# Attention over the scaled latent with a late value projection, keys squared and scaled from alternating banks, 20 weight slots

## The chip, the cores and the metric

The kernel runs on the 8 cores of one Trainium2 chip, each core working on its own 128 of 1024 tokens without talking to the others. The metric is the device time of the slowest core, in microseconds (us). A core has five engines: TensorE multiplies matrices into PSUM (8 banks of 512 fp32 columns), ScalarE, VectorE and GpSimd do elementwise work, and SyncE issues the loads. Each engine does its instructions strictly in the order in which they were written for it, and semaphores join the engines. In the profile TensorE is PE (its weight loads PEld), VectorE DVE, ScalarE ACT, GpSimd POOL, SyncE SP.

## What is computed

One layer: a projection of the normalised tokens, a windowed attention (A), a latent attention over all keys (B), gates, an output projection and a feed-forward part. The change touches attention B:

```python
def mla_attention(c_q, c_kv, k_rope, pos, g_cq, g_ckv, w_uq, w_ukv, g_q, g_k):
    q = (rms_norm(c_q, g_cq) @ w_uq).reshape(Bn, S, B_HEADS, B_QK_DIM)
    kv = (rms_norm(c_kv, g_ckv) @ w_ukv).reshape(Bn, S, B_HEADS, B_NOPE_DIM + B_V_DIM)
    k_nope, v = kv[..., :B_NOPE_DIM], kv[..., B_NOPE_DIM:]
    k = jnp.concatenate([k_nope, k_r], axis=-1)          # k_r: k_rope for every head
    q, k = rms_norm(q, g_q), rms_norm(k, g_k)             # and rope on their last 32 columns
    ...
    s = jnp.einsum('bqhd,bkhd->bhqk', qi, k).astype(jnp.float32) * scale
    p = jax.nn.softmax(s, axis=-1).astype(v.dtype)
    return jnp.einsum('bhqk,bkhd->bqhd', p, v)

merged = gt[:, :, 0] * (y_a @ w_branch_a[l]) + gt[:, :, 1] * (y_b @ w_branch_b[l])
x = x + merged @ w_out[l]
x = x + jnp.square(jax.nn.relu(rms_norm(x, g_mlp[l]) @ w_ff1[l])) @ w_ff2[l]
```

There are 8 heads B, a latent `c_kv` of 128 columns, 64 plain and 32 rotated key columns and 64 value columns a head.

## The kernel before

**Weights.** All weights come in 106 units of 128 x 1024 fp32 values (512 KB). SyncE loads a unit into a slot; ScalarE rounds it to a high part (`split_hi`, L677) into a ring of 4, VectorE computes the low part (`split_lo`, L1330 and L1332) into the slot, and TensorE does three products, high by high, low by high and high by low (L979). Units 0 to 25 go round EARLY_SLOTS slots; later units take the slot that comes free first, among them slots laid over buffers that are no longer used (LATE_SLOTS). SyncE's loads stand in one queue, in which the x tiles and token rows are mixed in; a load that waits holds all that follow. Units 26 to 29 and 30 to 33 are the projections of branch A and B, 34 to 41 the output projection, 42 to 105 the feed-forward part.

**Key loop.** Every core computes keys and values of all 8 tiles of 128 tokens. For tile n, TensorE makes the latent and rotary columns (`z_tile`, L1007), ScalarE copies them to `z_c` (`z_read`), TensorE transposes the latent, ScalarE and VectorE split it in high and low part, and `kv_tile(n)` (L1028) multiplies it with the key half and the value half of `w_ukv`, 3 products of 512 columns each, into banks 4 and 5. ScalarE copies the keys to SBUF and squares them there (`k_square`, L711 and L716); VectorE sums (`key_sum`), GpSimd makes the scale (`key_scales`, ending in `k_scale`), VectorE scales the keys in place (`key_scale`, L1458) and adds the rotated part (`key_rope`), and TensorE transposes them (`key_transpose`). VectorE reads the values from bank 5, times the latent's scale (`v_read`, L1453). GpSimd's `token_scales` makes that latent scale from the token's squares, in seven small instructions a tile that are linked one by one. Into the same loop the gate units, attention A (`scores_a`, `values_a`, the copies `pt_own_read` and `pt_halo_read`), the query's own norms and the gate bias are written by hand, so that each engine has one fixed order.

**Heads.** For head h TensorE transposes the probabilities (8 transposes, L988), does the scores of head h + 2 (L1201), or in the last two heads a unit of branch A, and then the values: 8 full fp32 matmuls (L1217, each two instructions) with the transposed probabilities `pT` against `v_nat`. ScalarE does the exponential (`exp_b`) and half of the copy of `pT` (`pT_read`), VectorE the maximum and the other half.

**Behind the last head.** TensorE does branch unit 28, transposes `yB`, does unit 29 and, once `yBT_lo` is there, branch B from unit 30 on. ScalarE's order behind the last head is `split_hi(30)`, `split_hi(31)`, `yBT_hi`; VectorE's is `split_lo(30)`, `yB`, `gate_a(0)`, `split_lo(31)`, `yBT_lo`.

Of the kernel before, what the change touches and what calls it, by code (L numbers as in the profile page):

```python
# [22 lines left out]
ALU = mybir.AluOpType  # L23
# [46 lines left out]
EARLY_SLOTS = 9  # L70
LATE_SLOTS = 18

QA_SLOTS, K_SLOTS, H_SLOTS = 1, 3, 5
# [27 lines left out]
def build(nc, t):  # L101
    with ExitStack() as ctx:
# [117 lines left out]
        v_at = here()  # L220
        v_nat = place("v_nat", [P, T, B_HEADS * V_DIM])
        mT_hi = place("mT_hi", [P, KD, P], F32R, at=v_at)
        mT_lo = place("mT_lo", [P, KD, P], F32R, at=v_at + 4096)
        x2T_hi = place("x2T_hi", [P, KD, P], F32R, at=v_at + 8192)
        x2T_lo = place("x2T_lo", [P, KD, P], F32R, at=v_at + 12288)
# [3 lines left out]
        uT_lo = place("uT_lo", [P, FF, P], F32R, at=kT_at + 16384)  # L229

# [113 lines left out]
        kr_products = sem("kr_products")  # L344
# [4 lines left out]
        k_copied = sem("k_copied")  # L349
# [3 lines left out]
        v_ready = sem("v_ready")  # L353
# [32 lines left out]
        pT_dve_ready = sem("pT_dve_ready")  # L386
        pv_done = sem("pv_done")
# [276 lines left out]
        def _(act):  # L664
# [21 lines left out]
            def z_read(n):  # L686
# [70 lines left out]
            act.activation(wkv_hi[:, :], wkv_raw[:, :], ACT.Copy, scale=cols[:, G_CKV:G_CKV + 1]).then_inc(wkv_hi_done, 1)  # L757
# [209 lines left out]
        def _(pe):  # L967
# [151 lines left out]
            def first_slot(n):  # L1119
# [13 lines left out]
                elif n == 7:  # L1133
                    pe.wait_ge(v_ready, T)
# [661 lines left out]
```

## Time and profile before

| what | value |
|---|---|
| median of the runs | 265.67 us (265.08 to 265.77) |
| the profiled execution's own time | 265.3 us |
| its span on the slowest core, core 2 | 263.5 us |
| PE, PEld, DVE, ACT, POOL busy | 94%, 78%, 81%, 76%, 28% of the span |
| granted TensorE clock, core 2 | 1.00 of full speed |
| spans of the 8 cores | 259.9 to 263.5 us |

Busy shares are means over stages with different limits: the key loop up to 109 us, the heads to 145, the branches and the output projection to 168, the feed-forward part to 260. An engine that is busy need not be the one that the others wait for; that is read from what stands directly ahead of a start. TensorE's ends are modelled, so that its groups overlap a little in the order-of-time view; the chain of waits gives the pace of a group.

### The profile page before, as it was taken

What the parts mean: (1) busy time and instruction counts of PE and PEld (TensorE: products, weight loads), DVE (VectorE), ACT (ScalarE), POOL (GpSimd) and SP (SyncE); (2) the same over time, 40 slices, a digit from 0 to 9 for tenths busy, and PEclk for the clock granted to TensorE, in tenths of its full rate; (3) what the DMA queues carried; (4) which work ended last, traced back from release to release, by engine and by line L of the source; (5) the groups of instructions that cost most, each with busy time, mean ns of one, the idle gap of its engine ahead of it and who ended that gap; (6) DMA issues with size and microseconds to landing.
All of it is one profiled execution on the core that took longest, in us unless ns stands there. A gap on an engine that the chain in (4) does not pass through costs nothing.

```text
span 263.5 us, 3763 instructions; the slowest of 8 cores (259.9 to 263.5 us)
## 1 busy us (share of the span) xinstructions
PE 247.9 (94%) x1300; PEld 204.9 (78%) x1300; DVE 213.3 (81%) x286; ACT 200.0 (76%) x291; POOL 73.6 (28%) x119
## 2 busy tenths in 40 slices
PE   7798987889999999999999989999999999999994
PEld 6686775678798887579999768788788888888883
DVE  1346986696899699898785999996999898998983
ACT  3265778699798968687758567789999999778760
POOL 3487775599888763000000000000000000000000
PEclk9999999999999999999999999999999999999999
DMA  7999999999939966299022698999999999999202
GB/s 160 289 279 290 321 284 301 345 307 317 361 105 310 359 199 227 81 266 356 24 81 88 203 310 284 287 343 338 332 349 326 323 317 325 348 325 341 111 1 80
DMA packets 19587, 67.80 MB, mean 257 GB/s; under 512 B 2504, under 2 KB 2890, under 8 KB 19438
## 3 DMA queue, kind: packets, MB, share of 16 engines
q1 hardware_dynamic: 19168, 67.43, 79.4%
q0 software_dynamic: 96, 0.12, 0.6%
q8 instruction: 10, 0.16, 0.3%
q14 instruction: 9, 0.07, 0.1%
q10 hardware_dynamic: 304, 0.01, 0.1%
HBM read 67.03 MB, written 0.52 MB: 256 GB/s over the span
## 4 chain that ended last, share of the span: by engine, by line
PE 63%; POOL 9%; DVE 8%; DMA 6%; issue 6%; SPq 4%; ACT 3%; DVEq 0%; POOLq 0%; ACTq 0%
PE PS L979 40%; PE PS L988 7%; DMA raw<-in_wq 6%; PE PS L1217 5%; PE PS L1201 4%; SPq L496 2%; POOL k_scale L553 2%; ACT w_hi L677 2%; DVE w_lo L1330 2%; PE PS L1028 2%; PE PS L1007 2%; DVE w_lo L1332 1%; POOL c_to_x L628 1%; POOL cx_scale L553 1%; PE PS L1098 1%
## 5 line engine op out<-in xcount | busy, mean ns | idle before, releaser
L1332 DVE SCALAR_TENSOR_TENSOR w_lo<-raw,cols,w_hi 128x1024 fp32r<-128x1024 f32 (+1 forms) x57 | 70.7, 1272 | 13.5 <-ACT w_hi L677 13.5
L677 ACT ACTIVATE w_hi<-raw,cols 128x1024 fp32r<-128x1024 f32 (+2 forms) x58 | 64.0, 1129 | 11.6 <-DMA raw<-in_wg 4.9
L1330 DVE TENSOR_TENSOR w_lo<-raw,w_hi 128x1024 fp32r<-128x1024 f32 x48 | 57.5, 1221 | 5.0 <-ACT w_hi L677 2.6
L677 ACT ACTIVATE w_hi<-raw 128x1024 fp32r<-128x1024 f32 x48 | 50.0, 1059 | 10.4 <-PE PS L979 10.4
L1007 PE MATMUL PS<-w_ckv,xT 128*128 128x160 f32 x128 | 21.4, 326 | 2.4 <-DVE w_ckv L1345 2.4
L1007 PEld LDWEIGHTS PS<-w_ckv,xT 128*128 128x128 f32 x128 | 20.0, 211 | 3.1 <-DVE w_ckv L1345 3.1
L979 PE MATMUL PS<-w_lo,x2T_hi 128*128 128x512 f32 x64 | 20.0, 393 | 0.6 <-DVE w_lo L1332 0.6
L979 PE MATMUL PS<-w_hi,x2T_hi 128*128 128x512 f32 x64 | 20.3, 398 | 0.0
L979 PE MATMUL PS<-w_hi,uT_hi 128*128 128x512 f32 x64 | 19.8, 390 | 0.0
L979 PE MATMUL PS<-w_hi,x2T_lo 128*128 128x512 f32 x64 | 19.8, 390 | 0.0
L979 PE MATMUL PS<-w_hi,uT_lo 128*128 128x512 f32 x64 | 19.7, 389 | 0.0
L979 PE MATMUL PS<-w_lo,uT_hi 128*128 128x512 f32 x64 | 19.7, 389 | 0.0
L979 PE MATMUL PS<-w_hi,hT_hi 128*128 128x512 f32 (+1 forms) x56 | 17.8, 411 | 1.4 <-ACT qb_nat L775 1.1
L979 PE MATMUL PS<-w_lo,hT_hi 128*128 128x512 f32 (+1 forms) x56 | 16.8, 390 | 2.0 <-DVE w_lo L1332 1.8
L1217 PEld LDWEIGHTS PS<-v_nat,pT 128*128 128x128 f32 x128 | 15.5, 192 | 1.3 <-ACT pT L892 0.7
L979 PE MATMUL PS<-w_hi,hT_lo 128*128 128x512 f32 (+1 forms) x56 | 15.9, 377 | 0.0
L1217 PE MATMUL PS<-v_nat,pT 128*128 128x64 f32 x128 | 15.3, 272 | 0.0
L979 PEld LDWEIGHTS PS<-w_lo,x2T_hi 128*128 128x128 f32 x64 | 11.8, 188 | 3.8 <-DVE w_lo L1332 1.4
L979 PEld LDWEIGHTS PS<-w_lo,hT_hi 128*128 128x128 f32 x56 | 9.7, 188 | 5.9 <-DVE w_lo L1332 3.7
L885 ACT ACTIVATE probs<-PS,b_bias,qb_scale 128x1024 f32<-128x1024 f32 x8 | 9.7, 1207 | 6.1 <-DVE b_bias L1589 5.8
L979 PEld LDWEIGHTS PS<-w_hi,x2T_lo 128*128 128x128 f32 x64 | 12.0, 188 | 2.6
L979 PEld LDWEIGHTS PS<-w_lo,uT_hi 128*128 128x128 f32 x64 | 12.0, 188 | 2.5
(247 smaller groups left out, 505.1 us busy)
## 6 DMA issues: line engine op xcount, KB each, us to landing
raw<-in_w SPq DMA_DIRECT2D x64, 512.0 KB, 9.0
raw<-in_wg SPq DMA_DIRECT2D x16, 512.0 KB, 13.0
raw<-in_wq SPq DMA_DIRECT2D x8, 512.0 KB, 13.2
x_nat<-in_x_tokens SPq DMA_DIRECT2D x8, 512.0 KB, 11.4
raw<-in_wo SPq DMA_DIRECT2D x8, 512.0 KB, 8.9
xT<-in_x_all SPq DMA_DIRECT2D x7, 512.0 KB, 13.0
raw<-in_wa SPq DMA_DIRECT2D x4, 512.0 KB, 10.6
raw<-in_wb SPq DMA_DIRECT2D x4, 512.0 KB, 4.6
```

Source lines behind the costliest of these rows:

```text
L496: sp.dma_start(raw[s][:, 0:unit_width(u)], unit_source(u)).then_inc(raw_landed[s], 16)
L553: return pool.tensor_tensor(out, in_, minus_half[0:in_.shape[0], 0:in_.shape[1]], ALU.pow)
L677: act.activation(w_hi[u % HI_RING][:, start:w], raw[s][:, start:w], ACT.Copy, scale=1.0 if g is None else g).then_inc(hi_done, 1)
L885: act.activation(probs[h % 2][:, :], pair(s_pair(h)), ACT.Exp, bias=b_bias[:, h:h + 1], scale=qb_scale[:, h:h + 1], accum_out=b_sum[:, h:h ...
L979: ins = pe.matmul(out, sides[low_side], w[:, c], start=first and n == 0, stop=last and n == 2)
L988: ins = pe.transpose(out_of(i), tile, ident[0:k, 0:k])
L1007: ins = pe.matmul(PS[:, z_bank(n), 0:CR], xT[n % 3][:, k, :], w_ckv[:, k, :], start=k == 0, stop=k == KD - 1)
L1028: ins = pe.matmul(out, a, w[:, c], start=i == 0, stop=i == 2)
L1201: ins = pe.matmul(out, q, k[:, c], start=i == 0, stop=i == len(products) - 1)
L1217: ins = pe.matmul(PS[:, 6, h * V_DIM:(h + 1) * V_DIM], pT[h % 2][:, k, :], v_nat[:, k, h * V_DIM:(h + 1) * V_DIM], start=k == 0, stop=k == ...
L1330: dve.tensor_tensor(w_lo[s][:, 0:w], raw[s][:, 0:w], hi, ALU.subtract).then_inc(unit_ready, 1)
L1332: dve.scalar_tensor_tensor(out=w_lo[s][:, 0:w], in0=raw[s][:, 0:w], scalar=g, in1=hi, op0=ALU.mult, op1=ALU.subtract).then_inc(unit_ready, 1)
```

## The change

Attention B now uses that the values are linear in the latent: probabilities times (latent times value weights) is (probabilities times latent) times value weights.

- `kv_tile` computes the keys alone: 3 products of 512 columns, into bank 4 or 5 by turns (`key_bank`). The high and low part of `w_ukv` are made for the key half only (`wk_hi`, `wk_lo`), the value half is scaled in fp32 by VectorE (`wv`).
- ScalarE squares the keys straight from the bank; the copy is gone. VectorE's `key_scale` reads the bank and writes `k_nat`.
- `v_read` becomes `latent_scale`: VectorE scales the 128 latent columns from `z_c` into `c_nat`.
- In a head, `latents_b` multiplies `c_nat` (now the loaded operand) with the 128 columns of `pT`, 8 full fp32 matmuls; ScalarE copies the 128 x 128 result (`pcT_read`), and `values_b` makes one fp32 matmul of 64 columns with `wv`, one head later. `pcT_read(7)` stands on ScalarE ahead of `split_hi(30)`, `values_b(7)` on TensorE behind branch unit 28.
- The room of `v_nat` goes to three more early slots (12); the late ones are 20. `mT` and `x2T` move to the room of `kT`; branch banks 7 and 3 become 3 and 7.
- `rotate_key` signals its three products by a shared step semaphore instead of one of its own.

The core of the diff:

```diff
-EARLY_SLOTS = 9
-LATE_SLOTS = 18
-QA_SLOTS, K_SLOTS, H_SLOTS = 1, 3, 5
+EARLY_SLOTS = 12
+LATE_SLOTS = 20
+QA_SLOTS, K_SLOTS, H_SLOTS = 1, 3, 4
...
-        v_nat = place("v_nat", [P, T, B_HEADS * V_DIM])
+        c_nat = place("c_nat", [P, T, KV_RANK])
+        pcT = [place(f"pcT{i}", [P, P]) for i in range(2)]
...
+        def key_bank(n):
+
+            return 4 + n % 2
...
             def k_square(n):
                 act.wait_ge(kv_done, n + 1)
-                if n >= 2:
-                    act.wait_ge(kT_done, n - 1)
-                act.activation(k_nat[n % 2][:, :, 0:NOPE], PS[:, 4, :].rearrange("p (h c) -> p h c", c=NOPE), ACT.Copy
-                               ).then_inc(k_copied, 1)
                 if n:
                     act.wait_ge(k_summed, n)
-                act.wait_ge(k_copied, n + 1)
-                act.activation(k_sq[:, :, :], k_nat[n % 2][:, :, 0:NOPE], ACT.Square).then_inc(k_squared, 1)
+                act.activation(k_sq[:, :, :], PS[:, key_bank(n), :].rearrange("p (h c) -> p h c", c=NOPE), ACT.Square
+                               ).then_inc(k_squared, 1)
...
-            act.activation(wkv_hi[:, :], wkv_raw[:, :], ACT.Copy, scale=cols[:, G_CKV:G_CKV + 1]).then_inc(wkv_hi_done, 1)
+            act.activation(wk_hi[:, :], wkv_raw[:, 0:HALF], ACT.Copy, scale=cols[:, G_CKV:G_CKV + 1]).then_inc(wkv_hi_done, 1)
...
+            def pcT_read(h):
+                act.wait_ge(pc_done, h + 1)
+                if h >= 2:
+                    act.wait_ge(pv_done, h - 1)
+                act.activation(pcT[h % 2][:, :], PS[:, 7, P * (h % 4):P * (h % 4 + 1)], ACT.Copy).then_inc(pcT_ready, 1)
...
             for h in range(B_HEADS):
                 if h + 1 < B_HEADS:
                     exp_b(h + 1)
+                if h:
+                    pcT_read(h - 1)
                 pT_read(h)
...
+            pcT_read(B_HEADS - 1)
             split_hi(30)
             split_hi(31)
...
-                for c, out in halves(4):
-                    for i, (a, w) in enumerate(((hi, wkv_hi), (hi, wkv_lo), (lo, wkv_hi))):
-                        ins = pe.matmul(out, a, w[:, c], start=i == 0, stop=i == 2)
+                for i, (a, w) in enumerate(((hi, wk_hi), (hi, wk_lo), (lo, wk_hi))):
+                    ins = pe.matmul(PS[:, key_bank(n), :], a, w[:, :], start=i == 0, stop=i == 2)
...
-            def values_b(h):
+            def latents_b(h):
+
                 pe.wait_ge(pT_act_ready, h + 1)
                 pe.wait_ge(pT_dve_ready, h + 1)
+                if h == 0:
+                    pe.wait_ge(c_nat_ready, T)
+                if h >= 4:
+                    pe.wait_ge(pcT_ready, h - 3)
                 for k in range(T):
-                    ins = pe.matmul(PS[:, 6, h * V_DIM:(h + 1) * V_DIM], pT[h % 2][:, k, :],
-                                    v_nat[:, k, h * V_DIM:(h + 1) * V_DIM], start=k == 0, stop=k == T - 1)
-                ins.then_inc(pv_done, 1)
+                    ins = pe.matmul(PS[:, 7, P * (h % 4):P * (h % 4 + 1)], c_nat[:, k, :], pT[h % 2][:, k, :],
+                                    start=k == 0, stop=k == T - 1)
+                ins.then_inc(pc_done, 1)
+
+            def values_b(h):
+
+                pe.wait_ge(pcT_ready, h + 1)
+                if h == 0:
+                    pe.wait_ge(wkv_ready, 2)
+                pe.matmul(PS[:, 6, h * V_DIM:(h + 1) * V_DIM], pcT[h % 2][:, :], wv[:, h * V_DIM:(h + 1) * V_DIM],
+                          start=True, stop=True).then_inc(pv_done, 1)
...
-                values_b(h)
+                if h:
+                    values_b(h - 1)
+                latents_b(h)
             branch_unit(U_A + 2)
+            values_b(B_HEADS - 1)
             pe.wait_ge(yB_ready, 1)
...
-            def v_read(n):
+            def latent_scale(n):
                 dve.wait_ge(c_scale_ready, n + 1)
-                dve.wait_ge(kv_done, n + 1)
-                dve.tensor_scalar(v_nat[:, n, :], PS[:, 5, :], cx_scale[:, n, 0:1], None, ALU.mult).then_inc(v_ready, 1)
+                dve.tensor_scalar(c_nat[:, n, :], z_c[n % 3][:, 0:KV_RANK], cx_scale[:, n, 0:1], None, ALU.mult
+                                  ).then_inc(c_nat_ready, 1)
 
             def key_scale(n):
-                k = k_nat[n % 2][:, :, 0:NOPE]
                 dve.wait_ge(k_scale_ready, n + 1)
-                dve.tensor_tensor(k, k,
+                if n >= 2:
+                    dve.wait_ge(kT_done, n - 1)
+                dve.tensor_tensor(k_nat[n % 2][:, :, 0:NOPE], PS[:, key_bank(n), :].rearrange("p (h c) -> p h c", c=NOPE),
                                   spread(k_scale[:, n, :].rearrange("p (h o) -> p h o", o=1), [P, B_HEADS, NOPE]), ALU.mult
                                   ).then_inc(k_scaled, 1)
```

## Rows read from the trace of the kernel before

**Rows 1.** Windows: length, busy time by engine (instructions), clock, DMA share, GB/s.
```profile
10.00:52.00 42.00, 37.62 (x188) 30.38 (x189) 28.07 (x41) 27.86 (x54) 30.11 (x48) 1.00 1.01 307
52.15:91.10 38.95, 36.99 (x225) 31.53 (x224) 33.01 (x74) 36.10 (x82) 34.32 (x51) 1.00 0.89 291
187.90:260.18 72.28, 72.25 (x330) 59.42 (x329) 64.54 (x55) 59.68 (x58) 0.00 (x0) 1.00 0.81 271
```

**Rows 2.** Order of time, ScalarE, unit 13: start, duration, what [idle before].
```profile
49.87 1.15 ACT L677 ACTIVATE w_hi<-raw,cols 128x1024 fp32r<-128x1024 f32 x1 [1.40 <-DMA raw<-in_wg]
```

**Rows 3.** Order of time, GpSimd, two instructions beside VectorE's of rows 4.
```profile
61.79 1.01 POOL L612 TENSOR_SCALAR kh_ss<-kh_ss,h_eps 64x2 f32<-64x2 f32 x1
...
75.38 0.27 POOL L637 TENSOR_SCALAR k_ms<-k_ss,r_ms 128x8 f32<-128x8 f32 x1 [0.56 <-DVE k_ss L1448]
```

**Rows 4.** Order of time, VectorE, in the key loop.
```profile
61.73 0.69 DVE L1458 TENSOR_TENSOR k_nat<-k_nat,k_scale 128x512 f32<-128x512 f32 x1 [1.89 <-POOL k_scale L553]
...
75.32 1.27 DVE L1492 SCALAR_TENSOR_TENSOR gate<-PS,cx_scale,gate 128x1024 f32<-128x1024 f32 x1
...
88.61 0.68 DVE L1512 COPY pt_halo<-PS 64x512 f32<-64x512 f32 x1
```

**Rows 5.** Waits of TensorE, 66 to 112 us: total, times, longest.
```profile
PE PS L988 <- DVE kva_halo L1424: 0.4, 1, 0.4
```

**Rows 6.** Order of time, TensorE, the two starts behind VectorE.
```profile
76.64 0.73 PE L979 MATMUL PS<-w_hi,hT_hi 128*128 128x512 f32 x2
...
89.43 1.08 PE L1096 MATMUL PS<-kva_own,pt_own 128*128 128x64 f32 x8
```

**Rows 7.** Chain that ended last, pieces in order of time: start, duration, what.
```profile
78.30 1.30 PE PS L1075 x8
...
83.36 2.17 PE PS L1007 x16
...
87.79 1.40 PE PS L1028 x6
...
116.63 0.88 PE PS L988 x8
117.52 1.40 PE PS L1201 x6
118.92 1.73 PE PS L1217 x16
...
144.72 1.43 PE PS L979 x6
146.15 0.45 PE PS L988 x4
```

**Rows 8.** Groups by line: busy us, mean ns of one, idle before.
```profile
L1453 DVE TENSOR_SCALAR v_nat<-PS,cx_scale 128x512 f32<-128x512 f32 x8 | 6.0, 744 | 1.2 <-POOL cx_scale L553 1.2
...
L1351 DVE TENSOR_TENSOR ckvT_lo<-PS,ckvT_hi 128x128 fp32r<-128x128 f32 x8 | 2.2, 280 | 1.3 <-ACT ckvT_hi L705 1.3
...
L705 ACT ACTIVATE ckvT_hi<-PS 128x128 fp32r<-128x128 f32 x8 | 2.1, 265 | 0.3 <-PE PS L988 0.3
```

**Rows 9.** Order of time behind the last head: ScalarE, then VectorE, then TensorE.
```profile
142.13 2.01 ACT L677 ACTIVATE w_hi<-raw 128x1024 fp32r<-128x1024 f32 x2
146.62 0.60 ACT L912 ACTIVATE yBT_hi<-PS 128x512 fp32r<-128x512 f32 x1 [2.48 <-PE PS L988]
...
143.21 1.22 DVE L1330 TENSOR_TENSOR w_lo<-raw,w_hi 128x1024 fp32r<-128x1024 f32 x1 [0.78 <-ACT w_hi L677]
144.76 0.69 DVE L1635 TENSOR_TENSOR yB<-PS,b_rsum 128x512 f32<-128x512 f32 x1 [0.33 <-PE PS L1217]
145.37 0.68 DVE L1629 TENSOR_TENSOR merged<-PS,gate 128x512 f32<-128x512 f32 x1
...
147.25 0.69 DVE L1641 TENSOR_TENSOR yBT_lo<-PS,yBT_hi 128x512 fp32r<-128x512 f32 x1
...
148.00 0.73 PE L979 MATMUL PS<-w_hi,yBT_hi 128*128 128x512 f32 x2
```

More of the change, by code:

```diff
@@ L219, in build @@
         junk = place("junk", [P, CR])
-        v_at = here()
-        v_nat = place("v_nat", [P, T, B_HEADS * V_DIM])
[L222 to L225, printed above, removed]
+        c_nat = place("c_nat", [P, T, KV_RANK])
+        pcT = [place(f"pcT{i}", [P, P]) for i in range(2)]
         kT_at = here()
@@ L229, in build @@
         uT_lo = place("uT_lo", [P, FF, P], F32R, at=kT_at + 16384)
+        mT_hi = place("mT_hi", [P, KD, P], F32R, at=kT_at)
+        mT_lo = place("mT_lo", [P, KD, P], F32R, at=kT_at + 16384)
+        x2T_hi = place("x2T_hi", [P, KD, P], F32R, at=kT_at + 12288)
+        x2T_lo = place("x2T_lo", [P, KD, P], F32R, at=kT_at + 16384 + 12288)
         x_at = here()
@@ L252, in build @@
         hT_lo = place("hT_lo", [P, KD, KEYS], F32R)
-        wkv_hi = place("wkv_hi", [P, W], F32R)
+        wk_hi = place("wk_hi", [P, HALF], F32R)
         wkv_raw_at = here()
         wkv_raw = place("wkv_raw", [P, W])
-        wkv_lo = place("wkv_lo", [P, W], F32R, at=wkv_raw_at)
+        wk_lo = place("wk_lo", [P, HALF], F32R, at=wkv_raw_at)
+        wv = place("wv", [P, HALF], at=wkv_raw_at + 4 * HALF)
         raw_at = []
@@ L343, in build @@
         kr_ready = sem("kr_ready")
-        kr_products = sem("kr_products")
         ckvT_done = sem("ckvT_done")
@@ L348, in build @@
         kv_done = sem("kv_done")
-        k_copied = sem("k_copied")
         k_squared = sem("k_squared")
@@ L352, in build @@
         k_scale_ready = sem("k_scale_ready")
-        v_ready = sem("v_ready")
+        c_nat_ready = sem("c_nat_ready")
         k_scaled = sem("k_scaled")
@@ L386, in build @@
         pT_dve_ready = sem("pT_dve_ready")
+        pc_done = sem("pc_done")
+        pcT_ready = sem("pcT_ready")
         pv_done = sem("pv_done")
@@ L433, in a_bank @@
         def a_bank(c):
-            return 7 if c == 0 else 0
+            return 3 if c == 0 else 0
         def b_bank(c):
-            return 2 + c
+            return 2 if c == 0 else 7
         def splits(n):
@@ L692, in z_read @@
                     act.wait_ge(kr_ready, n - 2)
+                    act.wait_ge(c_nat_ready, n - 2)
                 act.activation(z_c[n % 3][:, :], z, ACT.Copy).then_inc(z_copied, 1)
@@ L1090, in values_a @@
                 else:
-                    pe.wait_ge(k_copied, T)
+                    pe.wait_ge(k_scaled, T - 1)
                 pe.wait_ge(pt_own_ready, n + 1)
@@ L1369, in _ @@
             dve.wait_ge(wkv_hi_done, 1)
-            dve.scalar_tensor_tensor(out=wkv_lo[:, :], in0=wkv_raw[:, :], scalar=cols[:, G_CKV:G_CKV + 1], in1=wkv_hi[:, :],
+            dve.scalar_tensor_tensor(out=wk_lo[:, :], in0=wkv_raw[:, 0:HALF], scalar=cols[:, G_CKV:G_CKV + 1], in1=wk_hi[:, :],
                                      op0=ALU.mult, op1=ALU.subtract).then_inc(wkv_ready, 1)
+            dve.tensor_scalar(wv[:, :], wkv_raw[:, HALF:W], cols[:, G_CKV:G_CKV + 1], None, ALU.mult).then_inc(wkv_ready, 1)
             dve.wait_ge(key_pos_in, 16)
@@ L1470, in rotate_key @@
                 for out, x, table in ((kr_tmp[:, 0, :], kr, cos_k[:, n, :]),
-                                      (kr_tmp[:, 1, lower], kr[:, upper], sin_k[:, n, lower]),
-                                      (kr_tmp[:, 1, upper], kr[:, lower], sin_k[:, n, upper])):
-                    dve.scalar_tensor_tensor(out=out, in0=x, scalar=s, in1=table, op0=ALU.mult, op1=ALU.mult
-                                             ).then_inc(kr_products, 1)
-                dve.wait_ge(kr_products, 3 * (n + 1))
+                                      (kr_tmp[:, 1, lower], kr[:, upper], sin_k[:, n, lower])):
+                    dve.scalar_tensor_tensor(out=out, in0=x, scalar=s, in1=table, op0=ALU.mult, op1=ALU.mult)
+                then(dve.scalar_tensor_tensor(out=kr_tmp[:, 1, upper], in0=kr[:, lower], scalar=s, in1=sin_k[:, n, upper],
+                                              op0=ALU.mult, op1=ALU.mult))
                 dve.tensor_tensor(kr_rot[:, n % 3, :], kr_tmp[:, 0, :], kr_tmp[:, 1, :], ALU.add).then_inc(kr_ready, 1)
@@ L1522, in yA_read @@
                                   ).then_inc(yA_ready, 1)
-            v_read(0)
+            latent_scale(0)
             rotate_key(0)
@@ L1551, in _ @@
                 if n + 1 < T:
-                    v_read(n + 1)
+                    latent_scale(n + 1)
                     rotate_key(n + 1)
@@ L1593, in pT_read @@
                 if h >= 2:
-                    dve.wait_ge(pv_done, h - 1)
+                    dve.wait_ge(pc_done, h - 1)
                 dve.tensor_copy(pT[h % 2][:, 4:8, :], PS[:, 5, :].rearrange("p (k q) -> p k q", q=P)).then_inc(pT_dve_ready, 1)
```

8 lines of the change are left out of this document (4 added, 4 removed).

## The prediction

> **What bounds the kernel now.** I read the windows by stage first, then the engines' order of work at the places where one engine hands to another, then the chain of waits, which gives the pace of groups of matmuls. All times are of core 2 in the profiled execution.
>
> Up to about 52 us the loads bound it. The DMA engines are busy for the whole of 10 to 52 us (share 1.01) [rows 1], and ScalarE takes up unit 13 the moment that it has landed, at 49.87 us after 1.40 us of waiting [rows 2]. GpSimd's `token_scales(2)` stands behind a square that ScalarE issues after that unit, so the key loop gets its start from the loads.
>
> From 52 to about 89 us GpSimd sets the pace. It is busy for 34.32 of the 38.95 us from 52.15 to 91.10 [rows 1], and most of what is left is the 0.1 us from one of its small linked instructions to the next. Its one real wait before 89 us is 0.56 us [rows 3]. VectorE waits for it: `key_scale(2)` starts at 61.73 after 1.89 us of waiting for `k_scale` [rows 4]. TensorE looks full in the same stretch, since its longest wait from 66 us to the first head is 0.4 us [rows 5], but two handovers show that it is led. The gate bias runs on VectorE from 75.32 for 1.27 us and the gate unit that needs it starts at 76.64; the halo copy runs from 88.61 for 0.68 us and `values_a(0)` starts at 89.43 [rows 4, 6]. Both VectorE instructions stand in a queue that goes back to `key_scale` and so to GpSimd.
>
> From the first head on TensorE is the bound: 1.73 us of values in a head follow the group before without a gap [rows 7], and in the feed-forward part it is busy for 72.25 of 72.28 us [rows 1]. Whatever time is won or lost before that part arrives at the end whole.
>
> **The change part by part.** Times are against this execution: 265.3 us, of which 263.5 is the span and 1.8 lies around it. The median of the runs is 265.67, so 0.37 above it.
>
> *Key loop, TensorE.* Each key tile does 3 matmuls of 512 columns where it did 6: 1.40 us for 6, so 0.70 us less [rows 7]. Tiles 0 to 3 run before about 61 us, where loads and GpSimd decide, and give nothing. Tiles 4 to 7 lie in the full stretch: 4 x 0.70 = 2.8 us is the most that can come back.
>
> *Key loop, ScalarE and VectorE.* ScalarE loses a copy a tile, VectorE's 0.74 us read of the values becomes `latent_scale` over 128 columns. Nearest rows are 0.28 us for 128 columns from PSUM and those 0.74 for 512 [rows 8]; I take 0.28, same width, so 0.46 us a tile less on VectorE. `key_scale` stays 512 wide and now reads PSUM.
>
> *Key loop, GpSimd.* Its own work is not touched. But its small instructions grow when VectorE runs an instruction with two SBUF inputs: one of 1.01 us at 61.79 meets `key_scale(2)` (61.73) and the rotary product behind it, while one at 75.38 takes 0.27 us beside the gate bias, which reads PSUM and SBUF [rows 3, 4]. There are four such meetings with `key_scale` before 89 us. With `key_scale` on PSUM the first, 1.01 us, can become about 0.3. The Trainium skill has this as a rule (SBUF — State Buffer, Who interferes with whom): a VectorE instruction with two SBUF inputs contends with a GpSimd instruction that reads SBUF, one with at most one does not; the rows agree. The same section also speaks against the change: a `tensor_scalar` with all operands in SBUF can take both ports, and then whichever of the two engines comes second waits. By the first rule alone, with 0.7 us at each of the four meetings, TensorE's 2.8 us would come back whole and the time be 266.2; by the second, with bad luck, nothing would, and it would be 269.0.
>
> *What the loop gives.* TensorE cannot pass 76.6 and 89.4 us faster than the queue of GpSimd and VectorE allows. Walking through that queue, a freed GpSimd instruction often runs into the next weight split of VectorE, which blocks it just as `key_scale` did. Up to `values_a(0)` I get about 0.5 us (bounds -0.3, where `k_ms(3)` now meets a split, and 1.0). Behind it VectorE leads up to the second softmax maximum with one `latent_scale` in its queue: 0.46 more. So the loop gives 1.0 us, with 0 and 2.8 as ends; I keep nearer to 0 because of the two handovers [rows 4, 6]. The place of the next lateness is the same as now, the halo copy and then the maximum.
>
> *Heads.* A matmul in full fp32 is two instructions. 16 of them took 1.73 us with 64 columns, so 0.108 us each; 16 with 160 columns 2.17, so 0.136; 8 with 192 columns 1.30, so 0.163 [rows 7]. The last two are both 0.85 ns a column, which makes 0.109 us at 128 columns: the new product of probabilities and latents costs what the old values did (bounds 0.108 and 0.136; I take 0.109, 0.1 us over 8 heads; the upper end would add 3.5). Then comes `values_b(h - 1)`, one matmul of 64 columns, 2 x 0.108 = 0.22 us, in each of heads 1 to 7: 7 x 0.22 = 1.5 us. Nothing hides it, as TensorE is the bound here. Its new wait, for `pcT`, costs nothing: ScalarE's `pcT_read(h - 1)`, about 0.27 us [rows 8], runs during the transposes of head h and TensorE asks for it only after the 1.40 us of scores [rows 7]. On ScalarE `pT_read` stands behind it and comes 0.2 us later, inside the same 1.4 us. Sum of the heads: +1.6 us.
>
> *Behind the last head.* Call the end of its last full product E, now 144.72 [rows 7]. Now: `yB` runs at 144.76 beneath the branch unit of 1.43 us, its transposes take 0.45 us from 146.15, `yBT_hi` 146.62, `yBT_lo` 147.25, and the first unit of branch B starts at 148.00, E + 3.28 [rows 7, 9]. ScalarE had split units 30 and 31 long before, from 142.13. After the change ScalarE's queue has `pcT_read(7)` ahead of `split_hi(30)`, and it waits for E. VectorE's queue has `split_lo(30)` ahead of `yB`, and that waits for `split_hi(30)`. So: `pcT_read` to E + 0.3, `split_hi(30)` 1.06 to E + 1.3, `split_lo(30)` 1.22 to E + 2.5, `yB` 0.69 to E + 3.2, transposes 0.45 to E + 3.65, `yBT_hi` 0.60 to E + 4.3. VectorE meanwhile does `gate_a(0)` 0.68 and `split_lo(31)` to E + 4.9, then `yBT_lo` to E + 5.5; branch B starts at about E + 5.55. That is 2.3 us later, and it holds `values_b(7)`, which follows the branch unit. Without the queue order the least would be 0.22 for that matmul and 0.7 for a `yB` with no cover, about 1.0; the queues are written out, so I take 2.3. Behind it VectorE is 0.2 us better placed for the next splits: -0.2.
>
> *Slots and loads.* Twelve early slots let units 9 to 11 be issued some us sooner, but into a queue that is full to 52 us, in the same order: nothing. Two more late slots put two more units into the stretch around 110 to 139 us; TensorE waits for no load after that, so nothing either. Halving the split of the key weights lies beside loads. The new addresses of `mT` and `x2T` add no wait.
>
> **Sum:** -1.0 + 1.6 + 2.3 - 0.2 = +2.7 us, 265.3 + 2.7 = 268.0.
>
> **The rivals.** *The loop gives nothing.* `latent_scale` or a shifted split holds GpSimd, the `k_scale` of tile 3 comes 0.3 us late and all TensorE savings end in waits at the two handovers: +3.7 to 4.0, 269.0 to 269.3. For it: four instructions of GpSimd are within 0.1 us of a split in my walk. *The loop gives all.* GpSimd's chain shortens by over 2 us before `values_a(0)`, so that TensorE keeps its 2.8 us and leads: 268.0 - 1.8 = 266.2, slower but at the edge of what can be told. Against it: the splits. *Faster.* With 12 slots the units around 12 and 13 land sooner. ScalarE waits for raw weights just ahead of the loop (1.40 us before unit 13 [rows 2]), two more such waits stand before it, and each us that they shrink moves the start of GpSimd's chain. It decides from 2.7 us on; with some 4 us won the time is 264.0. Against it stands the DMA share of 1.01 and an unchanged order of loads [rows 1]. *The slots do not do what they say* is part of the forecast: their effect is nil in it.
>
> **How the numbers follow.** Forecast 0.62, loop gives nothing 0.17, loop gives all 0.13, faster 0.08. A measurement can tell about 0.3%, 0.8 us, from no change, so "same" is 264.9 to 266.5. Forecast and first rival are slower nearly whole; the second rival lies half in "same", with a little of the forecast's lower end: faster 0.08, same 0.09, slower 0.83. Range: from the second rival's 266.2 to the first one's 269.3 with the 0.37 of the median, 266.2 to 269.6.
>
> **What would show it.** After the change: the first branch B unit about 5.5 us behind the last product instead of 3.28, with TensorE idle over 1 us before the `yB` transposes and VectorE's split of unit 30 directly ahead of `yB`; heads of 4.23 us instead of 0.88 + 1.40 + 1.73 = 4.01 [rows 7]; 16 instructions of the new product in 1.74 us; the first head's transposes at about 111, not 112; GpSimd beside `key_scale` no longer stretched; `values_a(0)` still starting right behind the halo copy. I am wrong if the start of GpSimd's chain moves from 52 us by more than 1 us, if TensorE waits at neither handover, or if branch B follows sooner than E + 4.5.

## The result and the profile after

The changed kernel takes 269.8 us (median; 269.0 to 271.84) where the kernel before took 265.1 beside it: a ratio of 1.0176, 95% interval 1.0149 to 1.0203. Forecast was 268.0, with a range of 266.2 to 269.6. So slower is right, the size is not, and the time lies outside the range. Medians, ratios and mean spans, here and below, are taken over the executions in which neither half of the chip (four cores) fell into its slow state. The profiled execution took 270.3 us, its span is 268.5 us, again on core 2. Against the execution of [rows 1 to 9] its 5.01 us split up so (start of the span, first transposes of head 0, E as in the prediction, first unit of branch B, end):

| stretch | before, us | after, us | difference | forecast |
|---|---|---|---|---|
| start to head 0 (loop) | 111.96 | 113.35 | +1.39 | -1.0 |
| head 0 to E (heads) | 32.76 | 34.66 | +1.90 | +1.6 |
| E to branch B | 3.28 | 5.49 | +2.21 | +2.3 |
| branch B to end | 115.49 | 115.00 | -0.49 | -0.2 |

The miss is in the loop. TensorE's rows from key tile 6 to key tile 7, core 2 (start, duration, what, [idle before]), show where:

```profile
85.28 0.39 PE L1039 MATMUL PS<-wk_hi,ckvT_hi 128*128 128x512 f32 x1
85.52 0.40 PE L1039 MATMUL PS<-wk_lo,ckvT_hi 128*128 128x512 f32 x1
85.75 0.39 PE L1039 MATMUL PS<-wk_hi,ckvT_lo 128*128 128x512 f32 x1
85.98 0.27 PE L999 MATMUL PS<-ident,z_c 128*128 128x128 f32 x1
88.34 1.94 PE L1107 MATMUL PS<-kva_own,pt_own 128*128 128x64 f32 x8 [2.09 <-DVE pt_halo L1539]
90.20 1.97 PE L1109 MATMUL PS<-kva_halo,pt_halo 64*128 64x64 f32 x8
92.10 1.22 PE L990 MATMUL PS<-w_hi,hT_hi 128*128 128x512 f32 x2
...
98.39 0.53 PE L1039 MATMUL PS<-wk_hi,ckvT_hi 128*128 128x512 f32 x1
```

`values_a(0)` starts 1.09 us sooner than in [rows 6], but behind a wait of 2.09 us; before, it came 0.13 us behind the instruction ahead of it. And its first eight instructions then take 1.94 us, not 1.08. The windows behind the wait say why (length, busy times of PE, PEld, DVE, ACT, POOL with counts, granted clock, DMA share, GB/s):

```profile
80.00:86.20 6.20, 6.20 (x42) 5.54 (x42) 4.17 (x9) 6.20 (x19) 5.60 (x8) 1.00 0.92 297
86.20:88.30 2.10, 0.05 (x1) 0.00 (x0) 1.70 (x4) 2.10 (x4) 1.72 (x6) 0.99 1.01 336
88.40:90.40 2.00, 2.00 (x9) 1.88 (x10) 0.00 (x0) 1.21 (x2) 1.07 (x3) 0.50 1.01 317
90.40:92.40 2.00, 2.00 (x9) 1.88 (x10) 0.19 (x1) 0.00 (x0) 0.00 (x0) 0.50 0.94 303
92.40:94.40 2.00, 2.00 (x5) 1.52 (x5) 2.00 (x4) 0.00 (x0) 0.00 (x0) 0.50 1.00 348
94.40:96.40 2.00, 2.00 (x13) 1.68 (x12) 1.97 (x8) 0.36 (x1) 1.72 (x2) 0.83 0.90 336
```

TensorE was busy throughout at a clock of 1.00, then idle, and then busy throughout at 0.50, the 1.2 GHz level, until some time past 94.4. From `values_a(0)` to key tile 7 it took 10.05 us (88.34 to 98.39); before, 6.97 (89.43 to 96.40), with the clock at 1.00. So 3.1 us go in one stretch that the change does not touch.

The wait itself comes from VectorE, and that from GpSimd (rows in order of time, core 2, GpSimd first):

```profile
83.45 0.28 POOL L642 TENSOR_SCALAR k_ms<-k_ss,r_ms 128x8 f32<-128x8 f32 x1
83.82 2.72 POOL L558 TENSOR_TENSOR k_scale<-k_ms,minus_half 128x8 f32<-128x8 f32 x1
...
83.75 1.28 DVE L1358 SCALAR_TENSOR_TENSOR w_lo<-raw,cols,w_hi 128x1024 fp32r<-128x1024 f32 x1
86.57 0.69 DVE L1486 TENSOR_TENSOR k_nat<-PS,k_scale 128x512 f32<-128x512 f32 x1 [1.54 <-POOL k_scale L558]
87.18 0.41 DVE L1509 TENSOR_TENSOR k_nat<-kr_rot,k_scale 128x256 f32<-128x256 f32 x1
87.51 0.68 DVE L1539 COPY pt_halo<-PS 64x512 f32<-64x512 f32 x1
```

GpSimd's power for `k_scale(5)` takes 2.72 us; in the trace of before it takes 1.65. VectorE's weight split started 0.07 us ahead of it. Before, the split came 0.26 us behind the power. On core 2 VectorE's shorter read of the values is not what let the split go ahead: in both kernels it starts when ScalarE's high part of the weights is there, and before, VectorE stood idle for it (first the split before, then ScalarE's high part after, which ends at 83.71):

```profile
86.24 1.28 DVE L1332 SCALAR_TENSOR_TENSOR w_lo<-raw,cols,w_hi 128x1024 fp32r<-128x1024 f32 x1 [0.18 <-ACT w_hi L677]
```

```profile
82.58 1.13 ACT L682 ACTIVATE w_hi<-raw,cols 128x1024 fp32r<-128x1024 f32 x1
```

So there it is the end of ScalarE's high part against GpSimd's chain that sets which of the two comes first.

The other cores tell the same in three sizes. The stretch from `values_a(0)` to key tile 7 was 6.95 to 6.98 us on all eight cores before. After, it is 10.11 and 10.05 on cores 0 and 2 (wait 2.09), 8.57, 8.58 and 8.57 on cores 3, 5 and 6 (wait 0.93), and 6.95 to 6.97 on cores 1, 4 and 7 (wait 0.92 or 0.93). TensorE's gap there was 0.08 to 0.13 us on the eight cores before. So the longer power lies behind some 1.2 us of the 2.09 us wait; the other 0.93 us is there with the power at 1.65 us as well, since TensorE has less to do ahead of it.

The heads and what is behind them, in the chain of waits (start, length, what), which answers to [rows 7]:

```profile
118.08 0.87 PE PS L999 x8
118.95 1.39 PE PS L1211 x6
120.51 1.84 PE PS L1232 x16
...
146.16 1.85 PE PS L1232 x16
148.21 1.06 ACT w_hi L682
149.63 0.80 issue
150.43 0.68 DVE yB L1662
151.11 0.60 DVE merged L1656
151.71 1.13 DVE w_lo L1356
152.84 0.61 DVE yBT_lo L1668
153.50 3.08 PE PS L990 x12
```

The new product takes 1.84 us for 16 instructions; 0.17 us, from 120.34 to 120.51, are `values_b` ahead of it. Behind the last head the chain is the one that was forecast, `split_hi(30)`, `split_lo(30)`, `yB`, `gate_a(0)`, `split_lo(31)`, `yBT_lo`, and branch B starts at E + 5.49.

### The profile page after: what moved, and what is told of

The parts are those of the page before. It is cut to its first block, busy times and chain, and to the rows that moved or that the text cites. A ratio compares the mean times of both kernels' runs of the same rounds, so it can differ in the third digit from the quotient of the medians.

```text
span 268.5 us, 3750 instructions; the slowest of 8 cores (264.6 to 268.5 us)
## 1 busy us (share of the span) xinstructions
PE 248.6 (93%) x1292; PEld 208.3 (78%) x1292; DVE 209.7 (78%) x287; ACT 196.1 (73%) x291; POOL 75.2 (28%) x119
## 4 chain that ended last, share of the span: by engine, by line
PE 57%; DMA 12%; POOL 8%; DVE 6%; issue 5%; ACT 5%; SPq 5%; ACTq 0%; DVEq 0%; POOLq 0%
PE PS L990 39%; DMA raw<-in_wuq 7%; PE PS L999 6%; PE PS L1232 6%; DMA raw<-in_wg 4%; PE PS L1211 4%; POOL k_scale L558 3%; ACT w_hi L682 3%; SPq L501 2%; DVE w_lo L1356 1%; PE PS L1109 1%; PE PS L1107 1%; DVE w_lo L1358 1%; POOL cx_ms L629 1%; POOL cx_scale L558 1%
## 5 line engine op out<-in xcount | busy, mean ns | idle before, releaser
L1018 PE MATMUL PS<-w_ckv,xT 128*128 128x160 f32 x128 | 22.6, 339 | 3.7 <-DMA xT<-in_x_all 3.7
L1018 PEld LDWEIGHTS PS<-w_ckv,xT 128*128 128x128 f32 x128 | 21.4, 223 | 4.1 <-DVE w_ckv L1371 3.9
L1232 PE MATMUL PS<-pT,c_nat 128*128 128x128 f32 x128 | 16.1, 279 | 0.0
L1232 PEld LDWEIGHTS PS<-pT,c_nat 128*128 128x128 f32 x128 | 14.9, 192 | 0.7 <-ACT pT L894 0.7
L558 POOL TENSOR_TENSOR k_scale<-k_ms,minus_half 128x8 f32<-128x8 f32 x8 | 15.3, 1910 | 0.7
L990 PEld LDWEIGHTS PS<-w_hi,uT_lo 128*128 128x128 f32 x64 | 12.0, 188 | 2.5
```

The lines of the kernel that those rows point to most:

```text
L558: return pool.tensor_tensor(out, in_, minus_half[0:in_.shape[0], 0:in_.shape[1]], ALU.pow)
L990: ins = pe.matmul(out, sides[low_side], w[:, c], start=first and n == 0, stop=last and n == 2)
L1018: ins = pe.matmul(PS[:, z_bank(n), 0:CR], xT[n % 3][:, k, :], w_ckv[:, k, :], start=k == 0, stop=k == KD - 1)
L1232: ins = pe.matmul(PS[:, 7, P * (h % 4):P * (h % 4 + 1)], c_nat[:, k, :], pT[h % 2][:, k, :], start=k == 0, stop=k == T - 1)
```

## The experiments

In the table, "mean span" is the mean over a kernel's executions of the mean of its eight spans. The median is the time of the slowest core, which the worst of eight sets, so the mean span tells small effects best. The kernel before was measured again beside the experiments, with medians of 265.7 to 266.0 us and mean spans of 262.04 to 262.18. Beside the change itself it had 265.1, and no spans are on record for it there, so a median or a ratio of an experiment is not quite comparable with the change's. The kernel e_slots, which takes as long as the change, ran beside e_six, e_halo and e_tail and is the better measure for them.

| kernel | median, us | ratio to before, 95% interval | mean span, us |
|---|---|---|---|
| the change | 269.8 | 1.0176 (1.0149 to 1.0203) | 265.56 |
| e_halo | 267.9 | 1.0075 (1.0047 to 1.0103) | 263.92 |
| e_fill | 268.6 | 1.0099 (1.0073 to 1.0124) | 264.90 |
| e_six | 268.5 | 1.0108 (1.0082 to 1.0135) | 265.18 |
| e_nudge | 268.0 | 1.0091 (1.0057 to 1.0125) | 264.83 |
| b_wait | 269.0 | 1.0107 (1.0077 to 1.0138) | 264.36 |
| e_tail | 269.4 | 1.0116 (1.0079 to 1.0153) | 264.86 |
| e_slots | 269.8 | 1.0146 (1.0113 to 1.0179) | 265.82 |
| e_first | 269.6 | 1.0124 (1.0089 to 1.0158) | 265.56 |
| e_best | 265.8 | 1.0004 (0.9979 to 1.0030) | 261.97 |
| e_best6 | 266.1 | 1.0003 (0.9988 to 1.0017) | 262.10 |
| e_best9 | 265.7 | 0.9991 (0.9973 to 1.0008) | 261.94 |

**Six products again (e_six).**

```
+for again in range(2):
     for i, (a, w) in enumerate(((hi, wk_hi), (hi, wk_lo), (lo, wk_hi))):
         ins = pe.matmul(PS[:, key_bank(n), :], a, w[:, :], start=i == 0, stop=i == 2)
```

> The changed kernel, with the three products of each key tile issued twice into the same bank: the result stays what it was, and TensorE has its six products (about 0.7 us more per tile) back. Theory A (the saved products became idle time of TensorE in front of waits, and after such a wait the granted clock falls to half for some us): the waits shrink again, no stretch at half clock is left in the loop, and the time is 1 to 2 us SHORTER than the changed kernel's 269.8, 267.8 to 268.8, although TensorE does more. Theory B (the loop's loss comes from something else, and the saved TensorE time is a real gain): 1 to 4 us longer, 271 to 274. Theory C (TensorE's time in the loop doesn't matter either way): 269.5 to 270.1.

268.5 us: 1.3 us less than the change, with more work on TensorE. In the mean span it is 0.4, or 0.6 against e_slots, which is little more than the scatter. On seven cores `values_a(0)` comes without a wait and the stretch behind it takes 6.89 to 6.97 us; core 2, where the power took 2.73 us, still had a wait of 1.02 and 8.49 us. Core 4, the last of the first three products, the last of the repeated ones, and `values_a(0)` with no idle time ahead:

```profile
85.69 0.40 PE L1040 MATMUL PS<-wk_hi,ckvT_lo 128*128 128x512 f32 x1
...
86.39 0.39 PE L1040 MATMUL PS<-wk_hi,ckvT_lo 128*128 128x512 f32 x1
86.62 0.27 PE L999 MATMUL PS<-ident,z_c 128*128 128x128 f32 x1
86.74 1.08 PE L1108 MATMUL PS<-kva_own,pt_own 128*128 128x64 f32 x8
```

The products that the change saves were taking up time that TensorE now spends idle: theory B falls.

**Useless work in the wait (e_fill).**

```
 if n == 5:
+    for _ in range(5):
+        pe.matmul(PS[:, 2, 384:512], ident[:, :], ident[:, :], start=True, stop=True)
 if n in (5, 7):
     values_a(n // 2 - 2)
```

> The changed kernel with five matmuls of the identity (128 x 128, into columns of a bank that nobody reads, some 1.1 us together) on TensorE ahead of the wait of values_a(0): the wait's end stays where it is, but most of the wait is filled with work of no use. It parts the wait from what follows it. Theory A (what costs is the half clock after the idle wait): values_a(0) starts as late as in the changed kernel, but from there to the last key tile it is 7.0 us on the cores whose wait was 0.93 us (8.6 on three of them before), and under 10 on those whose wait was 2.09; 268 to 269.2 against 269.8. Theory C' (the wait itself is the loss, the clock a side effect): 269.5 to 270.2, with the stretch behind the wait as long as it was.

On all eight cores the stretch takes 6.92 to 6.96 us, and `values_a(0)` starts 1.92 us behind key tile 6, as on the cores of the change where the power took 1.65 us (1.88 to 1.90). No core had a power of 2.72 us for tile 5 in this execution, so the 2.09 us wait was not tried. Core 4, rows and the window behind them:

```profile
85.89 1.28 PE L1176 MATMUL PS<-ident 128*128 128x128 f32 x10
87.00 1.04 PE L1107 MATMUL PS<-kva_own,pt_own 128*128 128x64 f32 x8
```

```profile
87.00:94.00 7.00, 7.00 (x47) 6.21 (x45) 4.73 (x11) 4.83 (x8) 3.38 (x6) 1.00 0.97 314
```

`values_a(0)` is no earlier, and still 1.2 us of the median and 0.7 of the mean span are back. So the half clock behind the wait costs by itself, and it goes when TensorE is kept busy. The delay stays, and it costs too: e_halo, which has neither, is another 1.0 us faster in the mean span.

**The halo copy first (e_halo).**

```
+if n == 4:
+    pt_halo_read(0)
 second_split, *last_splits = other_splits if n < 6 else [None]
 ...
-elif n == 4:
-    pt_halo_read(0)
```

> The changed kernel, with the copy of the halo's probabilities (pt_halo, window group 0) moved on VectorE ahead of the second weight split and the key scaling of tile 5. Two things go with it: values_a(0) no longer waits behind GpSimd's power, and that split no longer starts just before the power of tile 5 (which took 2.72 us where the split came first and 1.65 where it came second). Theory A (idle wait, then half clock): the wait of 1.94 us ahead of values_a(0) falls under 0.8, the power takes 1.65 us on every core, from values_a(0) to the last key tile it is about 7.0 us instead of 10.1; the slowest core gains 1 to 2.5 us, 267.3 to 268.8 (the wait and the dip near 50 to 60 us that cores 1, 3 and 4 show are untouched). Theory C (the wait is hidden elsewhere, the loop is set by GpSimd's and VectorE's chain alone): 269.5 to 270.1.

1.9 us off the median, and with 1.6 the largest single gain in the mean span. Core 2, GpSimd, VectorE, TensorE:

```profile
83.72 1.65 POOL L558 TENSOR_TENSOR k_scale<-k_ms,minus_half 128x8 f32<-128x8 f32 x1
...
84.07 0.68 DVE L1539 COPY pt_halo<-PS 64x512 f32<-64x512 f32 x1 [0.40 <-PE PS L1095]
84.76 1.24 DVE L1358 SCALAR_TENSOR_TENSOR w_lo<-raw,cols,w_hi 128x1024 fp32r<-128x1024 f32 x1
...
86.06 1.00 PE L1107 MATMUL PS<-kva_own,pt_own 128*128 128x64 f32 x8
...
92.94 0.53 PE L1039 MATMUL PS<-wk_hi,ckvT_hi 128*128 128x512 f32 x1
```

No wait, the power of tile 5 at 1.65 us on all cores (that of tile 3 still takes 2.65 or 2.66), the stretch at 6.87 to 6.90 us on all cores. From key tile 3 to the first head the mean of the cores is 50.0 us; in the change 52.6, in the kernel before 52.4. So this part of the loop gains 2.4 us on the kernel before once no wait swallows it. How much of that is TensorE's saved products, and how much the shorter work on ScalarE, VectorE and GpSimd, was not parted.

**A short delay ahead of two splits (e_nudge).**

```
+if n in (2, 4):
+    for i in range(2):
+        dve.tensor_copy(spare[:, n // 2 - 1 + 2 * i, :], rows[:, 0:ROPE])
 second_split, *last_splits = other_splits if n < 6 else [None]
```

> The changed kernel with two useless copies of 128 x 32 (0.16 us each) on VectorE ahead of the second weight split of tiles 3 and 5, so that GpSimd's power of those tiles starts before the split and not 0.07 to 0.13 us after it. Theory (a split of two operands from SBUF that starts first holds GpSimd's power back for the split's 1.28 us; one that starts second doesn't): the power of tile 3 takes 1.65 us on all cores instead of 2.65, that of tile 5 too, wherever the split came first; the wait of 2.09 us at values_a(0) shrinks to about 1.2 on the cores that had it. With it the time falls by 0.5 to 1.5 us though VectorE does more, 268.3 to 269.3. Rival (the length of the power has to do with its data or the queue, not with the split's start): 2.65 us stays, and the time is 269.8 to 270.4.

In the change the power of tile 3 takes 2.65 or 2.66 us on all eight cores, with the split 0.12 or 0.13 us ahead of it. Core 2 of the change (first group) and of this kernel (second group):

```profile
65.51 2.65 POOL L558 TENSOR_TENSOR k_scale<-k_ms,minus_half 128x8 f32<-128x8 f32 x1
65.39 1.27 DVE L1358 SCALAR_TENSOR_TENSOR w_lo<-raw,cols,w_hi 128x1024 fp32r<-128x1024 f32 x1
```

```profile
67.52 1.65 POOL L559 TENSOR_TENSOR k_scale<-k_ms,minus_half 128x8 f32<-128x8 f32 x1
67.40 0.25 DVE L1589 COPY spare<-rows 128x32 f32<-128x32 f32 x2
67.57 1.27 DVE L1359 SCALAR_TENSOR_TENSOR w_lo<-raw,cols,w_hi 128x1024 fp32r<-128x1024 f32 x1
```

With the split 0.05 us behind the power instead of 0.12 ahead, it takes 1.65 us, on all eight cores; for tile 5 on seven (on core 6 the split was again 0.05 us ahead, and it took 2.73). Work of no use on VectorE shortened the kernel by 1.8 us in the median, a little more than expected, and by 0.7 in the mean span. A wait at `values_a(0)` is still there, 0.55 to 0.93 us and 2.10 on core 6, and on four cores the stretch behind it took 8.54 to 8.56 us.

**The same wait in the kernel before (b_wait).**

```
+for i in range(2 if n == 0 else 0):
+    dve.tensor_reduce(spare[0:HALO, i, :], PS[0:HALO, 7, :].rearrange("p (g c) -> p g c", c=64), AX.X, ALU.add)
 dve.tensor_copy(pt_halo[:, :, :], ...).then_inc(pt_halo_ready, 1)
```

> The kernel BEFORE, with two useless reductions of 64 x 512 (about 0.68 us each) on VectorE ahead of the halo copy that values_a(0) waits for: TensorE's wait there grows from 0.4 to about 1.8 us, and nothing else of the change is there. Theory A (idle wait, then half clock): the stretch from values_a(0) to the last key tile grows from 6.97 to 8.5 to 10.1 us, and the time by 2.5 to 4.5 us, 268.2 to 270.2. Theory C' (only the delay counts, or even that is absorbed): the stretch stays at 6.97 us and the time grows by 0 to 1.4 us, 265.7 to 267.2.

The wait became 1.10 to 1.32 us, shorter than the 1.8 expected, since it had been 0.1 and not 0.4 before: the 0.4 of [rows 5] stands at another place. On five cores the stretch behind it grew from about 7.0 us to 8.51 to 8.59, on core 6 to 10.11; on cores 1 and 2 it stayed at 6.98 and 6.96. Core 6, the start and windows behind it:

```profile
89.44 0.74 PE L1097 MATMUL PS<-kva_own,pt_own 128*128 128x64 f32 x5 [1.31 <-DVE pt_halo L1515]
```

```profile
91.40:93.40 2.00, 2.00 (x7) 1.59 (x7) 1.41 (x2) 0.27 (x1) 0.00 (x0) 0.50 0.47 193
93.40:95.40 2.00, 2.00 (x8) 1.55 (x7) 2.00 (x7) 0.00 (x0) 0.93 (x2) 0.50 0.03 8
95.40:97.40 2.00, 2.00 (x9) 1.76 (x8) 1.97 (x4) 0.84 (x1) 0.99 (x1) 0.50 0.78 172
```

1.27 us of useless work (both reductions, core 6) cost 2.3 us in the mean span and 2.8 us by the ratio. It needs nothing of the change.

**ScalarE's queue behind the last head (e_tail).**

```
-pcT_read(B_HEADS - 1)
 split_hi(30)
 split_hi(31)
+pcT_read(B_HEADS - 1)
```

> The changed kernel, with the splits of units 30 and 31 on ScalarE ahead of the copy of the last head's product with the latent (pcT_read(7)) instead of behind it. Theory: behind the last head the split of unit 30 started only 0.26 us after that copy, its low part kept VectorE until 150.43 us, and yB waited for it; with the splits ahead yB starts when values_b(7) ends, about 0.8 us earlier, and everything behind it moves: 268.5 to 269.1, 0.7 to 1.3 us under the changed kernel's 269.8. Rival (the stretch is set by the chain pc, pcT, values_b, yB itself, whatever stands in the queues): 269.5 to 270.1.

From the last head's transposes to those of `yB` it takes 6.78 or 6.79 us on every core, 7.61 or 7.62 in the change: 0.83 us, as expected, and 0.7 in the mean span. The median fell by only 0.4 us, less than expected; by the ratio it is 1.6, with an interval that overlaps with the change's; in the mean span it is 1.0 against e_slots, measured beside it. VectorE, core 3, now waits for `values_b` and not for the split:

```profile
144.94 1.23 DVE L1356 TENSOR_TENSOR w_lo<-raw,w_hi 128x1024 fp32r<-128x1024 f32 x1 [0.78 <-ACT w_hi L682]
148.32 0.69 DVE L1662 TENSOR_TENSOR yB<-PS,b_rsum 128x512 f32<-128x512 f32 x1 [2.16 <-PE PS L1241]
```

**The slots taken back (e_slots).**

```
-EARLY_SLOTS = 12
-LATE_SLOTS = 20
+EARLY_SLOTS = 9
+LATE_SLOTS = 17
```

> The changed kernel with 9 early slots and 17 in all (1, 3 and 4 late ones as in the changed kernel): loads are issued as far ahead as before. Theory A (the slots have no part in the loss): 269.4 to 270.2. Rival D (loads issued earlier share the bandwidth with the tiles of x that the loop needs next, and so delay it): 1 to 3 us shorter, 267 to 268.8. Rival E (the earlier loads are a gain that hides part of the loss): 0.5 to 2 us longer, 270.3 to 271.8.

No difference: 269.8 us, and 265.82 against 265.56 in the mean span. The slots do nothing measurable either way, as the forecast had it.

**The first key tiles alone (e_first).**

```
+for again in range(2 if 1 <= n <= 3 else 1):
     for i, (a, w) in enumerate(((hi, wk_hi), (hi, wk_lo), (lo, wk_hi))):
```

> The changed kernel with the three products of key tiles 1, 2 and 3 alone issued twice (same result). Ahead of the transposes that follow tiles 1 and 2, TensorE was idle for up to 2.2 and 2.8 us in the changed kernel, 1.1 and 1.5 in the kernel before, and the granted clock dips between 40 and 60 us on most cores of the changed kernel and on none of the kernel before. Theory A (the same thing as at values_a(0), earlier): from key tile 0 to key tile 3 it takes 22.7 us on the mean of the cores, as in the kernel before, instead of 23.9 (the loads make single cores differ by some us), with fewer dips between 40 and 60 us; the time falls by 0.5 to 1.3 us, 268.5 to 269.3. Rival D (that stretch is set by the landing of the weights and of x, and its 1.2 us are chance): 23.5 to 24.5 us and 269.5 to 270.3.

Its profile looks like theory A, 22.9 us from key tile 0 to 3 (mean of the cores) against 23.9 in the change and 22.7 before, but its time does not: the mean span is unchanged, the median is 269.6 us, and only the ratio, with 269.3, touches the edge of what A expects. Single cores differ by some 6 us in that stretch in one and the same kernel (21.46 to 27.11 in the change), as the loads land. The trace of b_wait, in which the first tiles are those of the kernel before, has 23.89 us there, as much as the change. So the 1.2 us lies within what one execution differs from another, and nothing shows it to be a cost of the change.

**Four orders mended (e_best), and with doubled products (e_best6, e_best9).**

```
 if n == 2:   # VectorE, ahead of the second split
+    for i in range(2):
+        dve.tensor_copy(spare[:, i, :], rows[:, 0:ROPE])
+elif n == 4:
+    pt_halo_read(0)
 ...
 split_hi(30)                      # ScalarE
 split_hi(31)
+pcT_read(B_HEADS - 1)
 ...
+values_b(B_HEADS - 1)             # TensorE
 branch_unit(U_A + 2)
-values_b(B_HEADS - 1)
```

> The changed kernel with four orders mended: the halo copy of window group 0 ahead of the second split of tile 5; two short copies ahead of that of tile 3 (the power starts first); the splits of units 30 and 31 ahead of the last copy of the product with the latent on ScalarE; values_b(7) ahead of unit 28 on TensorE. By the runs so far: 267.9 with the halo copy, less 0.8 for the splits' place, less 0.3 to 0.5 for values_b(7), less 0 to 1.0 for the power of tile 3: 265.6 to 266.8, about the kernel before's 265.8. If the gains of the loop are set by the loads or by the chain through GpSimd alone, 266.8 to 267.5.

> The kernel with the four mended orders and, with it, the products of key tiles 1, 2 and 3 issued twice. Theory A: the first stretch of the loop falls from 23.8 us to about 22.7, the rest stays; 264.6 to 265.5 against 266.0 without the doubling and 265.8 for the kernel before. Rival D: no change, 265.7 to 266.5.

> The kernel with the four mended orders and the products of key tiles 1 and 2 issued three times (1.4 us more TensorE work each, nothing doubled in tile 3). Theory A (waits of 2 us and more are there on most cores, and filling them costs nothing but saves the dip): 264.6 to 265.5, no dip between 40 and 60 us. If the filling is longer than the waits, it delays the loop by up to 1 us: 266 to 267. Rival D: 265.8 to 266.8.

265.8, 266.1 and 265.7 us: no different from the kernel before, and the doubling in the first tiles adds nothing. In e_best the mean of the cores from key tile 3 to the first head is 49.5 us, 2.9 less than before; branch B follows the last head's transposes by 8.53 us (9.95 in the change, 7.45 before). What the loop gains, the heads and the stretch behind them take. TensorE, core 4, behind the last head; `values_b` waits for `pcT`, but the transposes of `yB` wait for nothing:

```profile
144.48 0.43 PE L1242 MATMUL PS<-wv,pcT 128*128 128x64 f32 x2 [0.37 <-ACT pcT L902]
...
146.21 0.60 PE L1000 MATMUL PS<-ident,yB 128*128 128x128 f32 x4
```

## Why the prediction missed its size, step by step

**The loop: wrong, and this is the step that failed.** It was put as "1.0 us, with 0 and 2.8 as ends", and a loss was excluded by that lower end. The traced execution shows +1.39. The step had the place right: the next lateness, it said, is "the same as now, the halo copy". It also had TensorE's 0.70 us a tile right. It then let the savings that do not come through "end in waits", as its first rival has it, at a cost of nothing. That is what failed: as a wait at `values_a(0)` they were followed by a stretch at half clock. On core 2 the sum is 1.09 gained up to `values_a(0)`, 3.08 lost from there to key tile 7, 0.60 gained up to the first head. In the mean of the eight cores the half clock costs 1.4 us, and from key tile 3 to the first head the change stands at +0.2 us (52.6 against 52.4): there the loop as a whole gave nothing, and on the worst cores it lost. e_fill and b_wait show the cause from both sides: filled with useless work the wait is followed by no half clock, and made by hand in the kernel before it brings the same stretch. The hint was in the handover of [rows 4, 6]: TensorE came to `values_a(0)` 0.1 us too early as it was, and 2.1 us of work in front (tiles 4 to 6, 0.70 each) were about to go.

**GpSimd and VectorE: the mechanism named, the size missed.** The walk through the queues said that "a freed GpSimd instruction often runs into the next weight split", and the first rival had `k_scale(3)` 0.3 us late through a shifted split. It was the power itself that was caught, for 1.0 us at tile 3 on every core and for 1.07 at tile 5 on two. At tile 3 the margin was nothing to begin with: in the kernel before, split and power start within 0.01 us of each other on all eight cores. The part of the loop ahead of `values_a(0)` gave 1.09 us on core 2 where 0.5 was forecast, but the start of GpSimd's chain was also 2.03 us sooner there, at 50.12 and not 52.15, which the prediction had named as a sign of error. `key_scale` on PSUM did what was said: the instruction that took 1.01 us in [rows 3] takes 0.26. A later one, `cx_ms`, ran into a weight split (61.36 to 62.63) instead (core 2):

```profile
59.83 0.26 POOL L617 TENSOR_SCALAR kh_ss<-kh_ss,h_eps 64x2 f32<-64x2 f32 x1
...
61.57 1.20 POOL L629 TENSOR_SCALAR cx_ms<-c_ss,x_eps 128x1 f32<-128x1 f32 x1
```

The Trainium skill (SBUF — State Buffer, Who interferes with whom) has the sentence "Issue order, not op shape, decides who blocks." The trace agrees for the power: 2.65 us with the split 0.12 us ahead, 1.65 with it 0.05 us behind. For the split it does not: where the power came first, the split still took 1.27 us.

**The heads: right but 0.3 short.** The instruction of 128 columns takes 1.84 / 16 = 0.115 us, 0.006 above the 0.109 taken: 8 x 16 x 0.006 = 0.8 us. `values_b` takes 0.17, not 0.22: 7 x 0.05 = 0.35 less. The difference, some 0.4, is about what stands between +1.6 and +1.90. The head is 4.27 us, 4.23 was forecast.

**Behind the last head: right.** E + 5.49 against E + 5.55, the idle time of TensorE ahead of the `yB` transposes was 1.61 us, and the order of ScalarE's queue was worth 0.83 us of the 1.3 that lay over the least of 1.0 (e_tail); e_best, with `values_b(7)` ahead of the unit, took 1.4 us off in all.

**Slots: right** (e_slots). **Rivals:** "the loop gives nothing" came nearest, at 269.0 to 269.3 with the shifted split in it; the clock was in no rival, and so the range ended too low. The half clock strikes some cores and not others in one execution. That this makes it worse for the slowest core than for the mean is not shown: for e_slots, where both are on record, the mean span grew by 3.6 us (265.82 against 262.18) and the time by 3.9.

**What stays open:** the first key tiles. Idle gaps of up to 2.8 us ahead of the transposes behind tiles 1 and 2 and dips of the clock there are in the changed kernel's trace, but doubling the products there changed no time. In e_best the halo copy stands earlier than in the kernel before; whether that kernel would gain by the same order was not run. And nothing here tells which of two waits of one length is followed by half clock.

## What to carry to other kernels

Work taken off an engine that is not led by itself turns into a wait somewhere: find which one, and on TensorE count not only the wait but the stretch at half clock that may follow it. Before such a change, look where the next handover stands in the other engine's queue, and move it to the earliest place that its own input allows. Where one engine's long instruction can catch another's short one, an order that is safe by 0.1 us is not safe.

## What had not been expected of the hardware

- A wait of TensorE of 0.91 to 2.10 us amid full work at 1.00 could be followed by 0.50 for some us, and the loss came in fixed sizes: 1.6 us or 3.1 us in the stretch behind `values_a(0)`. Length alone does not decide. In the traces of the change and its variants, 15 of 34 waits of 0.91 to 0.94 us cost 1.6 us and the other 19 nothing; of four of 2.1 us, two cost 3.1 and two (e_tail, core 2; e_nudge, core 6) 1.6. Of the 55 starts without a wait, or with one of at most 0.13 us, none was followed by it.
- GpSimd's power on 128 x 8 takes 1.65 us, and 2.50 to 2.74 if a split of two SBUF operands started on VectorE 0.05 to 0.31 us ahead of it, in every such case of the traces, the kernel before included (cores 1 and 6, the first tiles). With the split 0.03 us ahead or less, or behind, the power was not lengthened, and the split stays at 1.24 to 1.32 us either way.
- In full fp32, 16 matmul instructions of 128 columns took 1.84 us, 0.115 us each, against 0.108 with 64 columns in the kernel before: nearly flat in that range.
